# Third block's feed-forward as seven block products, with the squared blocks kept in DRAM

### Which function is being tuned?

```python
def third_block(x, ...):
    ...
        x = layer_norm(DEEPNORM_ALPHA * x + mix, ln1_g[l], ln1_b[l])
        ff = jnp.square(jax.nn.relu(jnp.einsum('btd,df->btf', x, w1[l]) + b1[l]))
        ff = jnp.einsum('btf,fd->btd', ff, w2[l]) + b2[l]
        x = layer_norm(DEEPNORM_ALPHA * x + ff, ln2_g[l], ln2_b[l])
    return x
```

### What does the change do?

The two matrix products of the feed-forward are done by one level of Strassen's method (in Winograd's form). A pair of row blocks is a 2x2 arrangement of quarters: the weights of the pair give A11, A12, A21, A22 (each 128 columns by half of the inner blocks), the input gives B11 to B22 (half of its inner blocks by half of its tokens). Seven products A11 B11, A12 B21, S2 T2, S3 T3, A22 T4, S1 T1 and S4 B22 take the place of eight; S are sums of weight quarters made on GpSimd, T are sums of input quarters made on VectorE and GpSimd, and the products are put together from the PSUM banks on VectorE. All hidden blocks are computed first (16 pairs), squared on ScalarE and stored to DRAM; then four chunks of 8 blocks are read back as quarters, summed and split, and four pairs of output blocks are computed for each. The diff, cut to its core:

```diff
+FAST_ORDER = ("A11", "A12", "S2", "S3", "A22", "S1", "S4")
+FAST_FIRST, FAST_REST = FAST_ORDER[:2], FAST_ORDER[2:]
+FAST_INPUT = {"A11": "B11", "S2": "T2", "A12": "B21", "S3": "T3", "S1": "T1", "A22": "T4", "S4": "B22"}
...
+class FastPlan:
...
+        for c, chunk in enumerate(chunks):
+            a, b = chunk.pairs[:2]
+            self.order += [(s, o) for o in FAST_FIRST for s in (a, b)] + [(s, o) for s in (a, b) for o in FAST_REST]
+            self.order += [(s, o) for s in chunk.pairs[2:] for o in FAST_ORDER]
...
+class FastWeights:
...
+            s1, s2 = (t[:, 0:W] for t in self.sums_of)
+            first = min(pos[s, o] for o in ("S1", "S2", "S3"))
+            at = self.derived_at(first) - 4.5
+            yield at
+            pool.wait_ge(self.landed[s % 2], 32 * (s // 2) + 32)
+            if s:
+                pool.wait_ge(self.low_done, pos[s - 1, "S1"] + 1)
+            self.nc.gpsimd.tensor_tensor(s1, a21, a22, ALU.add).then_inc(self.summed, 1)
+            yield at + 1.4
+            if s:
+                pool.wait_ge(self.low_done, pos[s - 1, "S4"] + 1)
+            pool.wait_ge(self.summed, 4 * s + 1)
+            self.nc.gpsimd.tensor_tensor(s2, s1, a11, ALU.subtract).then_inc(self.summed, 1)
+            yield at + 2.8
+            self.nc.gpsimd.tensor_tensor(a21, a11, a21, ALU.subtract).then_inc(self.summed, 1)
+            yield self.derived_at(pos[s, "S2"]) + 1.8
+            pool.wait_ge(self.low_done, pos[s, "S2"] + 1)
+            self.nc.gpsimd.tensor_tensor(s2, a12, s2, ALU.subtract).then_inc(self.summed, 1)
...
+    def high(self, se):
+        for n, (s, o) in enumerate(self.plan.order):
+            W = self.plan.KQ[s] * P
+            yield self.derived_at(n)
+            if o in FAST_SUMS:
+                se.wait_ge(self.summed, 4 * s + FAST_SUMS.index(o) + 1)
+            else:
+                se.wait_ge(self.landed[s % 2], 32 * (s // 2) + 32)
+            if n >= self.slots:
+                se.wait_ge(self.used, n - self.slots + 1)
+            self.nc.scalar.activation(self.wh[n % self.slots][:, 0:W], self.source(s, o), ACT.Copy).then_inc(self.high_done, 1)
+    def low(self, ve):
+        for n, (s, o) in enumerate(self.plan.order):
+            W = self.plan.KQ[s] * P
+            yield self.derived_at(n) + 0.65
+            ve.wait_ge(self.high_done, n + 1)
+            self.nc.vector.tensor_tensor(self.wl[n % self.slots][:, 0:W], self.source(s, o), self.wh[n % self.slots][:, 0:W],
+                                         ALU.subtract).then_inc(self.low_done, 1)
...
+class FastLeadInputs:
...
+    def first_sums(self, ve):
+        full = self.inputs.full
+        for k in range(self.KQ):
+            yield self.norm.sized(1, k) + 0.9
+            ve.wait_ge(self.norm.scaled, DT + k + 1)
+            ve.wait_ge(self.inputs.ready["B11"], k + 1)
+            if k == 0:
+                ve.wait_ge(self.copied[0], 16)
+            self.nc.vector.tensor_tensor(full["T1"][:, k], full["T3"][:, k], full["T1"][:, k], ALU.subtract).then_inc(self.inputs.summed["T1"], 1)
+        for k in range(self.KQ):
+            yield self.norm.sized(1, self.KQ + k) + 0.9
+            ve.wait_ge(self.norm.scaled, DT + self.KQ + k + 1)
+            ve.wait_ge(self.inputs.summed["T1"], k + 1)
+            self.nc.vector.tensor_tensor(full["T2"][:, k], full["B22"][:, k], full["T1"][:, k], ALU.subtract).then_inc(self.inputs.summed["T2"], 1)
+            yield self.norm.sized(1, self.KQ + k) + 1.7
+            ve.wait_ge(self.inputs.summed["T2"], k + 1)
+            ve.wait_ge(self.inputs.ready["B21"], k + 1)
+            if k == 0:
+                ve.wait_ge(self.copied[1], 16)
+            self.nc.vector.tensor_tensor(full["T4"][:, k], full["T4"][:, k], full["T2"][:, k], ALU.subtract).then_inc(self.inputs.summed["T4"], 1)
+    def second_sums(self, pool):
+        full = self.inputs.full
+        for k in range(self.KQ):
+            yield self.norm.sized(1, self.KQ + k) + 0.9
+            pool.wait_ge(self.norm.scaled, DT + self.KQ + k + 1)
+            pool.wait_ge(self.inputs.summed["T1"], k + 1)
+            if k == 0:
+                pool.wait_ge(self.copied[2], 16)
+            self.nc.gpsimd.tensor_tensor(full["T3"][:, k], full["B22"][:, k], full["T3"][:, k], ALU.subtract).then_inc(self.inputs.summed["T3"], 1)
...
+class FastSpilled:
...
+                source = self.hidden[rows, side * HALF:side * HALF + HALF].rearrange("(k p) s -> p k s", p=P)
+                sp.dma_start(self.inputs.full[o][:, 0:KQ], source).then_inc(self.landed[o], 16)
...
+    def lowering(self, o, ve):
+        for c in self.chunks():
+            for k in range(self.plan.chunks[c].KQ):
+                yield self.low_time(c, o, k)
+                n = self.inputs.done(c) + k
+                ve.wait_ge(self.inputs.rounded[o], n + 1)
...
+                self.nc.vector.tensor_tensor(self.inputs.low[o][:, k], self.inputs.full[o][:, k], self.inputs.high[o][:, k],
+                                             ALU.subtract).then_inc(self.inputs.ready[o], 1)
+    def differences(self, ve):
+        full, summed = self.inputs.full, self.inputs.summed
+        for c in self.chunks():
+            for k in range(self.plan.chunks[c].KQ):
+                yield self.base(c) + 1.4 * k
+                if k == 0:
+                    ve.wait_ge(self.landed["T3"], 16 * c)
+                    ve.wait_ge(self.landed["B11"], 16 * c)
+                    ve.wait_ge(self.used, self.freed(c, "T1"))
+                self.nc.vector.tensor_tensor(full["T1"][:, k], full["T3"][:, k], full["B11"][:, k], ALU.subtract).then_inc(summed["T1"], 1)
+    def rests(self, ve):
+        full, summed = self.inputs.full, self.inputs.summed
+        for c in self.chunks():
+            for k in range(self.plan.chunks[c].KQ):
+                n = self.inputs.done(c) + k
+                yield self.base(c) + 2.2 + 1.4 * k
+                ve.wait_ge(summed["T3"], n + 1)
+                self.nc.vector.tensor_tensor(full["T2"][:, k], full["T2"][:, k], full["T1"][:, k], ALU.subtract).then_inc(summed["T2"], 1)
+    def lasts(self, ve):
+        full, summed = self.inputs.full, self.inputs.summed
+        for c in self.chunks():
+            for k in range(self.plan.chunks[c].KQ):
+                n = self.inputs.done(c) + k
+                yield self.base(c) + 2.9 + 1.4 * k
+                if k == 0:
+                    ve.wait_ge(self.landed["T4"], 16 * c)
+                ve.wait_ge(summed["T2"], n + 1)
+                self.nc.vector.tensor_tensor(full["T4"][:, k], full["T4"][:, k], full["T2"][:, k], ALU.subtract).then_inc(summed["T4"], 1)
...
+                self.nc.gpsimd.tensor_tensor(full["T3"][:, k], full["T2"][:, k], full["T3"][:, k], ALU.subtract).then_inc(summed["T3"], 1)
...
+class FastProducts:
...
+    def tensor(self, pe, lead_waits):
+        for n, (s, o) in enumerate(self.plan.order):
+            c, KQ, operand = self.plan.chunk_of[s], self.plan.KQ[s], FAST_INPUT[o]
+            first = s == self.plan.chunks[c].pairs[0]
+            w, acc, high, low = n % self.weights.slots, self.bank(s, o), self.inputs.high[operand], self.inputs.low[operand]
+            for k in range(KQ):
+                yield self.plan.at[n] + self.plan.ROW * k
+                if k == 0:
+                    if n < len(self.banks):
+                        lead_waits(pe, n)
+                    else:
+                        before, by = self.plan.order[n - len(self.banks)]
+                        pe.wait_ge(self.read_by[by], before + 1)
+                    pe.wait_ge(self.weights.low_done, n + 1)
+                if first:
+                    pe.wait_ge(self.inputs.ready[operand], self.inputs.done(c) + k + 1)
+                wk = slice(k * P, (k + 1) * P)
+                self.nc.tensor.matmul(acc[:], self.weights.wh[w][:, wk], high[:, k], start=(k == 0), stop=False)
+                self.nc.tensor.matmul(acc[:], self.weights.wh[w][:, wk], low[:, k], start=False, stop=False)
+                last = self.nc.tensor.matmul(acc[:], self.weights.wl[w][:, wk], high[:, k], start=False, stop=(k == KQ - 1))
+            last.then_inc(self.weights.used, 1)
...
+def third_feed_forward(nc, name, d, consts, cols, x, y, block_sum):
...
+    UP, DOWN = D_FF3 // P // 2, DT // 2
+    CHUNKS = D_FF3 // P // DT
+    plan = FastPlan([FastChunk(DT // 2, range(UP))] + [FastChunk(DT // 2, range(UP + DOWN * c, UP + DOWN * c + DOWN)) for c in range(CHUNKS)],
+                    {0: 18.0, 4: 34.0})
...
+                def first_adding():
+                    for s in downs:
+                        j, tile = (s - UP) % DOWN, u[s % 2]
+                        lower = y[:, 2 * j, :]
+                        yield plan.end(s, "A11") + 0.8
+                        pool.wait_ge(products.kept, s + 1)
+                        if s < UP + DOWN:
+                            pool.wait_ge(y_ready, 2 * j + 2)
+                        else:
```

(257 more changed lines are left out.)

208 lines of the change are left out of this document (added).

### Where does the old version spend its time?

The page is one execution under the profiler, slowest core; times in us unless marked ns, Lnnn a source line. Parts: engine busy times, 40 slices in busy tenths (PEclk is TensorE's granted clock), DMA queues, the critical chain, the costliest instruction groups (busy, mean ns, idle before and its releaser), DMA issues. The chain is left out here.

```text
span 4072.5 us, 52923 instructions
## 1 busy us (share of the span) xinstructions
PE 3847.0 (94%) x21004; PEld 3035.7 (75%) x21004; DVE 1730.0 (42%) x2847; ACT 1302.6 (32%) x2309; POOL 469.9 (12%) x334
## 2 busy tenths in 40 slices
PE   9998999989997889999999999999788889999998
PEld 5787887867666768888888757767577768888886
DVE  3343423134566644222222355666566553333234
ACT  4354222123565342111101164555333231111112
POOL 1000000020004030000000231112424130000001
PEclk9999999999999999999999999999889899999999
DMA  2001111121112111111111112111201111111111
GB/s 91 29 31 55 32 49 44 47 87 32 41 31 89 41 43 47 46 52 47 46 52 45 37 44 69 51 52 52 95 33 33 37 32 47 52 47 47 52 47 58
DMA packets 87425, 199.46 MB, mean 49 GB/s; under 512 B 18873, under 2 KB 20345, under 8 KB 87241
## 3 DMA queue, kind: packets, MB, share of 16 engines
q1 hardware_dynamic: 87240, 196.96, 15.6%
HBM read 183.75 MB, written 15.14 MB: 49 GB/s over the span
## 5 line engine op out<-in xcount | busy, mean ns | idle before, releaser
L460 ACT ACTIVATE b_ffn_wh<-b_ffn_raw 128x1024 fp32r<-128x1024 f32 (+1 forms) x136 | 141.9, 1044 | 612.1 <-PE b_ffn_space L431 612.1
L430 PE MATMUL b_ffn_space<-b2f_x_lo,b_ffn_wh 128*128 128x512 f32 x800 | 314.9, 394 | 0.0
L429 PE MATMUL b_ffn_space<-b2f_x_hi,b_ffn_wh 128*128 128x512 f32 x800 | 312.8, 391 | 0.0
L431 PE MATMUL b_ffn_space<-b2f_x_hi,b_ffn_wl 128*128 128x512 f32 x800 | 312.8, 391 | 0.0
L521 DVE TENSOR_TENSOR b_ffn_wl<-b_ffn_raw,b_ffn_wh 128x1024 fp32r<-128x1024 f32 (+2 forms) x140 | 179.1, 1280 | 214.0 <-ACT b_ffn_wh L460 183.0
L429 PE MATMUL b_ffn_space<-b3f_hidden_hi,b_ffn_wh 128*128 128x512 f32 x512 | 199.2, 389 | 0.0
L430 PE MATMUL b_ffn_space<-b3f_hidden_lo,b_ffn_wh 128*128 128x512 f32 x512 | 199.2, 389 | 0.0
L431 PE MATMUL b_ffn_space<-b3f_hidden_hi,b_ffn_wl 128*128 128x512 f32 x512 | 199.2, 389 | 0.0
L430 PE MATMUL b_ffn_space<-b3f_x_lo,b_ffn_wh 128*128 128x512 f32 x480 | 189.3, 394 | 0.0
L429 PE MATMUL b_ffn_space<-b3f_x_hi,b_ffn_wh 128*128 128x512 f32 x480 | 187.3, 390 | 0.5 <-DVE b_ffn_wl L521 0.5
L431 PE MATMUL b_ffn_space<-b3f_x_hi,b_ffn_wl 128*128 128x512 f32 x480 | 186.9, 389 | 0.0
(11 more groups left out here) (679 smaller groups left out, 9079.5 us busy)
## 6 DMA issues: line engine op xcount, KB each, us to landing
b_ffn_raw<-w SPq DMA_DIRECT2D x62, 512.0 KB, 3.5
b_ffn_raw<-w_ffn SPq DMA_DIRECT2D x44, 512.0 KB, 3.5
all_x<-xT SPq DMA_DIRECT2D x16, 512.0 KB, 7.6
b_ffn_raw<-w_ffo SPq DMA_DIRECT2D x16, 512.0 KB, 3.6
g_heads<-na_done SPq DMA_DIRECT2D x16, 512.0 KB, 2.8
b3m_ahead<-w_gqkv SPq DMA_DIRECT2D x24, 256.0 KB, 3.3
b_ahead<-w_qk SPq DMA_DIRECT2D x16, 256.0 KB, 2.7
sgu_feed_raw<-w_au SPq DMA_DIRECT2D x16, 256.0 KB, 2.6
```

Source lines behind the costliest of these rows:

```text
L429: nc.tensor.matmul(acc[i][:, c], wh[i][:, wk], xh[:, c], start=(k == 0), stop=False)
L430: nc.tensor.matmul(acc[i][:, c], wh[i][:, wk], xl[:, c], start=False, stop=False)
L431: last = nc.tensor.matmul(acc[i][:, c], wl[i][:, wk], xh[:, c], start=False, stop=(k == st.KT - 1))
L460: nc.scalar.activation(wh[i][:, 0:st.KT * P], raw[i][:, 0:st.KT * P], ACT.Copy).then_inc(hi_done, 1)
```

### How fast was the old version?

| | before |
|---|---|
| median of 3 runs | 4084.05 us (4078.59 to 4085.95) |
| span of the profiled execution | 4072.5 us |
| PE busy | 3847.0 us, 94% |
| PE weight loads (overlap PE) | 3035.7 us, 75% |
| VectorE (DVE) busy | 1730.0 us, 42% |
| ScalarE (ACT) busy | 1302.6 us, 32% |
| GpSimd (POOL) busy | 469.9 us, 12% |
| HBM read, written | 183.75 MB, 15.14 MB |

### What happened to the run time?

Slower: a run takes 0.96% more time than it did.

| | before | after |
|---|---|---|
| median | 4085.0 us (4078.6 to 4096.2, 4 runs) | 4120.1 us (4116.3 to 4131.0, 4 runs) |
| ratio after / before, 95% interval | | 1.0096 (1.0072 to 1.0120) |
| span of the profiled execution | 4072.5 us | 4122.1 us |
| PE busy | 3847.0 us, 94% | 3811.7 us, 92% |
| VectorE busy | 1730.0 us, 42% | 1993.8 us, 48% |

The kernel became 35 us slower. The two spans differ by 50 us, because the stages ahead of the changed one ran some 15 us later in the profiled execution of after; their code is the same. So the stages are compared from their own start, the first matmul of the mean (3306.5 us before, 3321.3 us after): 766.0 us to the end before, 800.8 us after, a difference of 34.8 us, which is that of the medians.

The account below looks back on a forecast made before the run. TensorE was taken to set the pace: 4084 us, less 87 for matmuls saved, plus 32 for waits at four changes of group and 10 for the opening, gave 4039 us, between 4008 and 4074.

Parts of the forecast that it names:

- The matmuls that fall away: Feed-forward: 384 of 3,072 matmuls fall away on the path that sets the end, at most 87 us back.
- The work of the other engines in the first part: First part, per pair of blocks: VectorE 9 us, ScalarE 10, GpSimd 5, all hidden behind TensorE's 19.1 us.
- VectorE's total in the second part: Second part, per four pairs: VectorE comes to 78 us, 15 of them lost to GpSimd, against TensorE's 76 us.
- "8 us each" for the wait at a change of group: Second part: TensorE waits for VectorE at each of four changes of group, 8 us each, 32 us in all.
- GpSimd's interference: Second part: two thirds of GpSimd's 46 us meet VectorE operations on SBUF alone, costing VectorE 15 us per four pairs.
- The opening: Start of the feed-forward: 12 sums and 28 remainders on VectorE against 8 remainders before, put at 10 us.
- The other side: Second part: GpSimd slows nearly every VectorE operation, some 105 us per group; with longer opening about 4130 us; slower 0.11.

### Why was the prediction wrong?

**The matmuls that fall away.** The prediction took 384 matmuls at 0.228 us, 87 us, as lying on the path. That held: in the first part (the 16 pairs of hidden blocks) TensorE runs without a gap at the old pace once the opening is over, and with the input preparation of the second part cut down on GpSimd and VectorE the kernel took 4029 us, 55 us less than before.

**The work of the other engines in the first part.** It was said to be hidden, and it is (441 matmuls in 100 us, VectorE half idle).

**VectorE's total in the second part.** The prediction counted 78 us per group of four pairs, 15 of them lost to GpSimd. VectorE was busy 77 to 81 us in each group of 102 us. The sum was right.

**The step that failed: "8 us each" for the wait at a change of group.** A group is the four pairs of output blocks that use one chunk of hidden blocks as input; at a change the next chunk takes over the input buffers. What TensorE loses there is the main cause of the slowdown: 26 us at each change, 103.5 us for the four, more than the 87 us that the products save, because VectorE then has 50 us of work for which TensorE's own work gives it 25 us. The prediction compared VectorE's work per group (78 us) with TensorE's time per group (76 us) and put 8 us on each change without counting what has to be done in it. Of the 81 us between the predicted 4039 and the measured 4120 us, some 71 lie here.

The seven input quarters have one buffer each, and T1, with which the chain of sums begins, can't be overwritten until the last pair's sixth product is done. The remainder of B11, which TensorE needs first, is written over B11 itself and so has to wait for the T1 sum, which reads B11; only the four remainders of B21 are free to come earlier. From there TensorE has one product left, then four that need only B11 and B21, then four more of the first pair, 9 products of 2.73 us or 25 us, until it needs the last quarter, B22. In that stretch VectorE makes its 12 sums and 28 remainders (one of them begins 1 us before it) and goes on with the weights and the finished products: 60 operations, 50 us busy between 3776 and 3828 us. 25 us are missing, however idle VectorE is before and afterwards.

With the remainders and 8 of 12 sums cut to 32 of 512 columns the kernel took 4062.8 us, with GpSimd's additions cut in the same way 4064.0 us, and with both and the first inputs moved to the front 4029.2 us, where 13 of the 103.5 us were left. That VectorE begins late for want of a second set of buffers is read from the code and the trace; no run had one. Order and clock are not it: with the first inputs put ahead in VectorE's queue the time was 4116.5 us, with TensorE kept busy in the wait by 54 matmuls into an unused bank 4120.2 us.

**GpSimd's interference.** It was forecast that VectorE's operations on SBUF take longer beside GpSimd, at 15 us per group, and the price was right: with GpSimd's additions cut 56 us came back over four groups. What was not seen is where it falls: not spread over a group in which VectorE has some slack, but mostly within the 50 us in which TensorE depends on VectorE, where the remainders took 15 us less with GpSimd's additions cut.

**The opening.** 10 us were put there; it costs 21 us more than before, the second term that was too small (11 of the 81 us). The traces alone say so, no run took it apart. VectorE is busy 45 of the 46 us from 3340 to 3386 us with the norm, the sums and the remainders, and TensorE waits for the T2 remainders (`own_low`), once for 13.8 us. Its waits (in all, times, longest) from 3340 to 3390 us:

```profile
PE b_ffn_space L1610 <- DVE b_ffn_in_own_low L1404: 14.7, 3, 13.8
...
PE b_ffn_space L1610 <- DVE b_ffn_in_x_low L1402: 2.1, 2, 1.9
```

It looks like the mechanism of a change of group, with the norm in VectorE's queue in addition; no run tested that.

**The other side.** The sentence on how the kernel could end slower named GpSimd slowing VectorE until a group takes some 105 us, 4130 us in all. A group took 102 us and the kernel 4120 us, but not on the way named there: VectorE was busy only 77 to 81 us of a group, and with GpSimd's additions cut 56 of the 103.5 us came back. That the number lies close is in part luck.

### What carries over to other kernels?

When a stage trades TensorE's work for another engine's, do not compare the two engines' totals over a period. Find the instant at which the other engine may begin (the release of a single buffer) and the instant at which TensorE needs the last result, and compare the work between them with TensorE's work in the same stretch. Count work handed to GpSimd to relieve VectorE as waiting of VectorE wherever VectorE reads two operands from SBUF at that time: here cutting the 36 additions of a group short gave back 14 us at each change.

### What did the runs show of the hardware?

- A VectorE subtraction of 128x32 with both inputs in SBUF took 0.18 us alone and 1.24 us when it started beside a GpSimd addition, and then ended within 0.04 us of it. Making a VectorE operation sixteen times shorter thus did not make it cheap: with GpSimd at full length the shortened remainders still took 0.59 to 0.68 us on average at a change.
- From 3790 to 3800 us, among waits of 6.8, 3.0 and 2.4 us, TensorE's granted clock was 0.50, its lower level of 1.2 GHz, and the matmuls at that level took 0.63 us in the records in place of 0.39. This looks like a loss in the profile, but a kernel with TensorE kept busy in the wait took the same time (4120.2 against 4120.1 us): the engine would have waited for VectorE in any case.
- The 1 MB loads of the hidden blocks took a median of 7.1 to 7.6 us to land (the 512 KB weight loads 4.3 in place of 3.5 us), at up to 388 GB/s. With the preparation on VectorE and GpSimd cut down, the loads unchanged, all that was left of the 103.5 us at the four changes was 13 us.
